# Four projection chunks as three fp32r products, and gelu's sigmoid two gates earlier

### What is the reference?

```python
proj = h @ w_in[l]                       # (256, 1024) @ (1024, 4804)
u, hq, hf, hi, hg, cq, ckv, kidx, widx, gates = jnp.split(proj, split_at, axis=-1)
# s5 branch: u -> ... -> y
y = jax.nn.gelu(y)
y = y * jax.nn.sigmoid(y @ w_glu + b_glu)
# mixing
g = jax.nn.sigmoid(gates).reshape(bsz, seq, 3, 1024)
mixed = g[:, :, 0] * y_ssm + g[:, :, 1] * y_hg + g[:, :, 2] * y_att
```

### What was edited?

Before the opening's products, ScalarE copies `hT` to `hT_h` (fp32r) and VectorE subtracts it to give `hT_l`. The chunks u, hq, hf and hv are each divided into a high part (ScalarE, into one of two places, `pT` or `kv`) and a low part (VectorE, written over the chunk's own slot), and each product becomes three. Apart from that, ScalarE's sigmoid for gelu goes from behind gates 9, 10 and 11 to between gates 9 and 10.

```diff
@@ scalar @@
+            def high_part(*name):
+                n, home = job_at[name], div_at[name][1]
+                act.wait_ge(raw_full[n % RAW], full_value[n])
+                act.activation(high[home], raw[n % RAW], ACT.Copy).then_inc(S("high_made"), 1)
...
             for l in range(DEPTH):
                 L = LAYER(l)
+                for g in range(4):
+                    taken(act, *(("xT", g) if l == 0 else ("hT", 0, 1, g)))
+                act.activation(hT_h, hT, ACT.Copy).then_inc(S("hT_high"), 1)
+                high_part("u", l)
+                high_part("hq", l)
...
                 evac(uT, ("u", l), by(256))
+                high_part("hf", l)
                 evac(hq, ("hq", l), by(256))
+                high_part("hv", l)
...
-                for c in range(9, 12):
-                    gate(c)
+                gate(9)
                 act.wait_ge(S("gelu_in"), L)
                 act.activation(ysig, yg, ACT.Sigmoid, scale=2 * math.sqrt(2 / math.pi)).then_inc(S("gelu_sig"), 1)
+                gate(10), gate(11)
@@ tensor @@
+            def parts(name, k):
+                m, home = div_at[name]
+                pe.wait_ge(S("low_made"), m + 1)
+                return [w[:, :].rearrange("p (k n) -> p k n", k=k) for w in (high[home], low[job_at[name] % RAW])]
+
+            def three(dst, left, right, x_left, start, stop):
+                ins = None
+                for i, (a, b) in enumerate(((0, 0), (1, 0), (0, 1))):
+                    ins = mm(dst, left[a] if x_left else left[b], right[b] if x_left else right[a], start and i == 0, stop and i == 2)
+                return ins
+
+            def by_column_3(name, x):
+                w = parts(name, KD)
+                b = bank_for(*name)
+                for m in range(2):
+                    for k in range(KD):
+                        ins = three(b[:, 256 * m:256 * m + 256], [wp[:, k, m * P:(m + 1) * P] for wp in w],
+                                    [xp[:, k, :] for xp in x], False, k == 0, k == KD - 1)
+                done(ins, *name)
...
+                pe.wait_ge(S("hT_low"), L)
                 for name in ("u", "hq", "hf"):
-                    by_column((name, l), (name, l))
-                by_token(("hv", l), ("hv", l), 256, hT)
+                    by_column_3((name, l), (hT_h, hT_l))
+                by_token_3(("hv", l), (hT_h, hT_l))
@@ vector @@
+            def low_part(*name):
+                n, (m, home) = job_at[name], div_at[name]
+                dve.wait_ge(S("high_made"), m + 1)
+                dve.tensor_tensor(low[n % RAW], raw[n % RAW], high[home].bitcast(F32), ALU.subtract
+                                  ).then_inc(S("low_made"), 1)
...
             for l in range(DEPTH):
                 L = LAYER(l)
+                dve.wait_ge(S("hT_high"), L)
+                dve.tensor_tensor(hT_l, hT, hT_h.bitcast(F32), ALU.subtract).then_inc(S("hT_low"), 1)
+                for name in ("u", "hq", "hf", "hv"):
+                    low_part(name, l)
                 dve.wait_ge(S("rms"), L)
                 dve.wait_ge(S("kid"), L)
```

More of the change, by code:

```diff
@@ L198, in hybrid_kernel @@
         bank_free = [S(f"bank_free{i}") for i in range(8)]
+        raw_at = arena[0]
         raw = [sb(f"raw{i}", [P, SLOT]) for i in range(RAW)]
@@ L227, in hybrid_kernel @@
         small_end = arena[0]
+        hT_at = arena[0]
         hT = sb("hT", [P, KD, T])
+        gates_at = arena[0]
         gates = sb("gates", [P, 24, T])
@@ L237, in hybrid_kernel @@
         qiT = sb("qiT", [P, 2, T])
+        kT_at = arena[0]
         kT = sb("kT", [P, 4, T])
@@ L262, in hybrid_kernel @@
         sp_ = [place(f"sp{i}", [P, 2, T], F32, arena[0] + 4096 + 2048 * i) for i in range(2)]
+        lq_at = arena[0]
         lq = [sb(f"lq{i}", [P, 2, T]) for i in range(2)]
@@ L308, in hybrid_kernel @@
         tab_tmp = [place("tab_tmp0", [P, STILES, P], F32, tmp_at), place("tab_tmp1", [P, STILES, P], F32, ffn_end)]
+        hT_h = place("hT_h", [P, KD, T], F32R, gates_at + 8192)
+        hT_l = place("hT_l", [P, KD, T], F32R, gates_at + 16384)
+        low = [place(f"low{i}", [P, SLOT], F32R, raw_at + 4 * SLOT * i) for i in range(RAW)]
+        high = {home: place("high_" + home, [P, SLOT], F32R, at)
+                for home, at in (("pT", ssm_base + 12288), ("kv", kT_at))}
         c_raw = place("c_raw", [P, 2, 2, SSM_N], F32, ssm_base)
@@ L332, in hybrid_kernel, with divided @@
         LAYER = lambda l: l + 1
+        def divided(l):
+            return ((("u", l), "pT"), (("hq", l), "kv"), (("hf", l), "pT"), (("hv", l), "kv"))
+        N_DIV = len(divided(0))
+        div_at = {name: (N_DIV * l + i, home) for l in range(DEPTH) for i, (name, home) in enumerate(divided(l))}
         def wide(ap, shape):
@@ L977, in chunk, with by_token_3 @@
                 return raw[n % RAW]
+            def parts(name, k):
[7 more added lines that the diff above has]
+                return ins
+            def by_token_3(name, x):
+                w = parts(name, KD)
+                b = bank_for(*name)
+                for tb in range(TB):
+                    for k in range(KD):
+                        ins = three(b[:, 256 * tb:256 * tb + 256], [xp[:, k, tb * P:(tb + 1) * P] for xp in x],
+                                    [wp[:, k, :] for wp in w], True, k == 0, k == KD - 1)
+                done(ins, *name)
+            def by_column_3(name, x):
+                w = parts(name, KD)
+                b = bank_for(*name)
+                for m in range(2):
+                    for k in range(KD):
+                        ins = three(b[:, 256 * m:256 * m + 256], [wp[:, k, m * P:(m + 1) * P] for wp in w],
+                                    [xp[:, k, :] for xp in x], False, k == 0, k == KD - 1)
+                done(ins, *name)
             def by_token(name, label, n, lhs, blocks=range(TB)):
```

### What did one profiled run look like?

How to read it: one execution, slowest core, us unless ns; L and a number is a source line. 1 busy time by engine, 2 the same in 40 slices (tenths; PEclk the granted TensorE clock), 3 DMA queues, 4 the chain that set the end, 5 groups by cost and what they waited for, 6 DMA issues and landing times.

```text
span 1752.7 us, 23113 instructions
## 1 busy us (share of the span) xinstructions
PE 1697.2 (97%) x8639; PEld 1431.9 (82%) x8639; DVE 1258.4 (72%) x1173; ACT 923.8 (53%) x822; POOL 263.1 (15%) x395
## 2 busy tenths in 40 slices
PE   8999999999999999899999999999999999999994
PEld 7787789999888778788888888888888888888873
DVE  1868145455346723589889899898898888898885
ACT  2114004434111410377777777777777777776772
POOL 6806200591400540100000000000000000000000
PEclk9999999999999999899999999999999999999997
DMA  8332337555434234499899899899899999998990
GB/s 272 116 126 79 120 122 260 178 185 187 127 114 134 79 120 144 146 369 364 331 367 377 318 368 378 317 374 376 319 372 343 346 377 333 357 372 326 367 364 37
DMA packets 228798, 454.06 MB, mean 259 GB/s; under 512 B 7322, under 2 KB 78028, under 8 KB 228732
## 3 DMA queue, kind: packets, MB, share of 16 engines
q1 hardware_dynamic: 227120, 448.33, 71.1%
q0 software_dynamic: 1504, 4.82, 0.9%
q10 hardware_dynamic: 108, 0.03, 0.0%
HBM read 452.09 MB, written 1.05 MB: 259 GB/s over the span
## 4 chain that ended last, share of the span: by engine, by line
PE 90%; DVE 5%; issue 2%; ACT 2%; POOL 1%; DMA 0%; DVEq 0%; POOLq 0%; SPq 0%; ACTq 0%
PE bank L957 83%; PE bank L1343 2%; PE bank L1410 1%; ACT split L763 1%; PE bank L1147 1%; PE bank L1157 1%; PE bank L1004 1%; DVE y_l L1813 1%; PE bank L1429 1%; POOL stat L624 0%; PE bank L1430 0%; DVE lk L1548 0%; PE bank L1196 0%; DVE h_t L1496 0%; DVE stat L1486 0%
## 5 line engine op out<-in xcount | busy, mean ns | idle before, releaser
L1482 DVE TENSOR_TENSOR split<-raw,split 128x2048 fp32r<-128x2048 f32 x336 | 768.5, 2291 | 110.9 <-ACT split L763 107.5
L763 ACT ACTIVATE split<-raw 128x2048 fp32r<-128x2048 f32 x336 | 645.3, 1923 | 233.2 <-PE bank L957 211.4
L957 PE MATMUL bank<-split,xe_h 128*128 128x512 f32 x1792 | 575.3, 393 | 1.1 <-DVE xe_l L1778 1.1
L957 PEld LDWEIGHTS bank<-split,xe_h 128*128 128x128 f32 x1792 | 337.1, 188 | 71.7 <-issue 1.4
L957 PE MATMUL bank<-split,xe_l 128*128 128x512 f32 x896 | 349.5, 390 | 0.0
L957 PE MATMUL bank<-split,et_h 128*128 128x512 f32 x896 | 285.6, 390 | 3.3 <-DVE et_l L1799 2.1
L957 PE MATMUL bank<-hT,raw 128*128 128x256 f32 x960 | 214.5, 383 | 0.0
L957 PEld LDWEIGHTS bank<-hT,raw 128*128 128x128 f32 x960 | 181.9, 191 | 29.8 <-issue 5.3
L957 PEld LDWEIGHTS bank<-split,et_h 128*128 128x128 f32 x896 | 168.2, 188 | 38.8 <-DVE et_l L1799 2.3
L957 PEld LDWEIGHTS bank<-split,xe_l 128*128 128x128 f32 x896 | 168.9, 189 | 33.6
L623 POOL TENSOR_SCALAR stat<-stat 128x1 f32<-128x1 f32 (+1 forms) x10 | 1.9, 194 | 1177.6 <-DVE stat L1490 1172.8
(11 more groups left out here) (331 smaller groups left out, 1763.4 us busy)
## 6 DMA issues: line engine op xcount, KB each, us to landing
raw<-in_moe_w_gate_dram SPq DMA_DIRECT2D x112, 1024.0 KB, 5.1
raw<-in_moe_w_up_dram SPq DMA_DIRECT2D x112, 1024.0 KB, 5.2
raw<-in_moe_w_down_dram SPq DMA_DIRECT2D x112, 1024.0 KB, 5.0
raw<-in_w_in_dram SPq DMA_DIRECT2D x36, 1024.0 KB, 5.1
raw<-in_ffn_w_gate_dram SPq DMA_DIRECT2D x11, 1024.0 KB, 5.1
raw<-in_ffn_w_up_dram SPq DMA_DIRECT2D x11, 1024.0 KB, 5.1
raw<-in_ffn_w_down_dram SPq DMA_DIRECT2D x11, 1024.0 KB, 5.0
raw<-in_w_o_dram SPq DMA_DIRECT2D x8, 1024.0 KB, 5.2
```

The costliest lines, as they stand in the source:

```text
L763: act.activation(whi[(N_SPLIT + j) % SPLIT], raw[s], ACT.Copy).then_inc(S("hi_full"), 1)
L957: ins = pe.matmul(dst, lhs, rhs, start=start, stop=stop)
L1482: dve.tensor_tensor(wlo[m], raw[s], whi[m].bitcast(F32), ALU.subtract).then_inc(S("lo_full"), 1)
```

### How long did it take before?

| | before |
|---|---|
| median of 3 runs | 1756.86 us |
| profiled execution, its own time | 1754.48 us |
| its span | 1752.7 us |
| mean granted clock of TensorE | 0.988 |
| TensorE busy | 1697.2 us (97%) |
| VectorE busy | 1258.4 us (72%) |
| ScalarE busy | 923.8 us (53%) |
| GpSimd busy | 263.1 us (15%) |
| bytes moved, mean rate | 454.06 MB, 259 GB/s |

### Faster or slower?

Run time went down by 1.3%.

| | before | after |
|---|---|---|
| median, measured together | 1755.92 us (4 runs, 1753.73 to 1757.0) | 1732.22 us (4 runs, 1731.61 to 1733.23) |
| ratio, 95% interval | | 0.9867, 0.9850 to 0.9884 |
| profiled execution, its span | 1754.48, 1752.7 us | 1731.61, 1729.8 us |
| mean granted clock of TensorE | 0.988 | 0.991 |
| TensorE, VectorE, ScalarE, GpSimd busy | 1697.2, 1258.4, 923.8, 263.1 us | 1683.2, 1276.0, 941.7, 273.9 us |

The account below looks back on a forecast made before the run. TensorE was taken to bound both changed places: 9.6 - 0.5 - 2.4 - 1.2 = 5.5 us from the chunks plus 5.0 us from the sigmoid, 10.5 us off 1756.86. Forecast 1746.4 us, range 1741 to 1752.

Parts of the forecast that it names:

- The chunks: Opening products u, hq, hf, hv of both layers: 5.76 us each instead of 6.96, so 9.6 us less for eight.
- Layer 1's start: Layer 1's chain hT high, hT low, u low (about 6.5 us) just about spans cq and kvi; charged 0.5 us.
- The level chain: VectorE's chain after hf comes 3.6 us earlier, not 4.8: charged 1.2 us per layer, 1.2 more in layer 0 for GpSimd.
- The low parts of hf and hv: VectorE's low parts, 2.29 us each, fit under the previous chunk's product with under 1 us to spare.
- The way to slower that was named: GpSimd in layer 0's opening stretches those low parts fourfold, TensorE held some 6 us: about 1764 us; slower given 0.04.
- The gelu output: TensorE's 2.5 us wait for yg in each layer goes with the sigmoid ahead of gates 10 and 11: 5.0 us.
- 4.1 us of charges: Taken off the chunks' 9.6 us: 0.5 for layer 1's start, 2.4 for the level chain, 1.2 for GpSimd in layer 0.

### Why was the prediction wrong?

The outcome: 23.7 us less, 1755.92 to 1732.22 us. The main cause is the chunks' shorter products: 9.5 us in the two profiled executions, whose spans differ by 22.9 us. Then come the waits for the gelu output, 5.6 us; a wait for VectorE's level chain in layer 0 that went, 3.6 us; a pause of VectorE at the kernel's end that went, 2.1 us; and a clock that fell less, 2.9 us on balance. Against them stands 0.7 us of a new wait. The two parts of the change were also run alone. The divided products gave 1743.07 beside 1757.45 us, 14.4 us; the sigmoid's move gave 1750.71 us, 6.7 us. That is 21.1 us in sum, and by the measured ratios the two multiply to 0.9870 where 0.9867 was measured for both.

**The chunks: right.** The prediction said 1.2 us for each of eight chunks, 9.6 us, from starts 0.36 us apart in the feed-forward part. The traces show 4.97 us in layer 0 and 4.55 us in layer 1, 9.5 us. The mechanism: the copies of u and hq out of their banks lie 6.90 us apart before and 5.65 us after, so 16 plain fp32 products of 128x256 took 6.90 us here and the three fp32r products for each of them 5.65 us.

**Layer 1's start: right, and small.** 0.5 us had been charged for hT and u divided late. Layer 1's four chunks gave 0.4 us less than layer 0's, all of it at u: from kvi to u it took 6.06 us in layer 1 and 5.66 us in layer 0.

**The level chain: wrong, and in its sign.** This is the step that failed. The prediction noted that TensorE already waited 3.5 us for the chain in layer 0 and that the chain would come 3.6 us earlier where TensorE came 4.8. It charged 1.2 us in each layer for that, plus 1.2 us for GpSimd. Of these 3.6 us, 0.7 us came, at the start of the chain in layer 0; nothing came in layer 1, where the chain had slack before. And 3.6 us came back instead.

The reason for both is GpSimd. Its cos and sin tables end in six operations of 128x1024 of about 2 us, and from 70.6 us on they lay on top of levels 5 and 6: a multiplication of VectorE that takes 0.42 us alone took 2.46 us there. After the change these six start at 80.2 us. With GpSimd's tables held back until the levels were done and nothing else changed, level 5's four multiplications fell from 8.2 to 1.7 us, the 3.5 us wait was gone and the kernel took 1753.06 us beside 1757.45 (ratio 0.9977, 0.9966 to 0.9987). With the chunks divided but TensorE multiplying plainly by the high part alone (the products with the low parts left out), so that the chain had no head start on TensorE, the 3.5 us were gone too, a wait of 1.1 us had come at level 7, and the time was 1752.84 us. In the full change level 7 runs 1.9 us earlier and the wide operations start 1.9 us later than there, and that wait is missing. So GpSimd put off carries the 3.6 us. What keeps a later wait away, as the two traces read, is VectorE being past level 7 when GpSimd's widest operations begin, and not an earlier start of the chain: it started at 47.80 us, only 1.4 us earlier than before.

That late start is the 0.7 us, and the prediction had its way wrong. It took the chain to start when hf ends, 3.6 us earlier. But VectorE first has to scale `cqs` with GpSimd's `stat`, and GpSimd had been put off by VectorE's low parts, so VectorE waited 3.0 us for it (VectorE's timeline before, then after):

```profile
36.95 0.88 DVE L1509 TENSOR_SCALAR cqs<-bank,stat 128x256 f32<-128x256 f32 x2 [27.56 <-POOL stat L674]
```

```profile
44.23 0.88 DVE L1584 TENSOR_SCALAR cqs<-bank,stat 128x256 f32<-128x256 f32 x2 [2.99 <-POOL stat L691]
```

The rows were there: in the trace before, the level chain's operations of one shape took 0.4 to 2.5 us each. The prediction took contention for a cost that grows, where it is a matter of which operations meet.

The traces show how they meet. Before, at level 5 (VectorE's timeline, then GpSimd's):

```profile
74.84 2.46 DVE L1550 TENSOR_TENSOR hR<-hR,hP 128x256 f32<-128x256 f32 x1
77.34 2.00 DVE L1552 TENSOR_TENSOR hP<-hP 128x256 f32<-128x256 f32 x1
```

```profile
74.61 2.42 POOL L602 TENSOR_TENSOR cos_t<-cos_t,tab_tmp 128x1024 f32<-128x1024 f32 x1
77.10 1.96 POOL L603 TENSOR_TENSOR sin_t<-cos_t,wpow 128x1024 f32<-128x1024 f32 x1
```

GpSimd's operation starts first, and VectorE's multiplication ends a quarter of a microsecond after it (74.61 + 2.42 = 77.03 us against 74.84 + 2.46 = 77.30 us): it waited for all of it. After the change the same thing is seen the other way round, at the low part of hT:

```profile
16.60 2.29 DVE L1577 TENSOR_TENSOR hT_l<-hT,hT_h 128x2048 fp32r<-128x2048 f32 x1 [7.21 <-ACT hT_h L805]
```

```profile
16.74 2.21 POOL L594 TENSOR_TENSOR sc<-sc 128x8 f32<-128x8 f32 x1
```

VectorE starts first, and GpSimd's operation of 128x8, which took 0.20 us before, takes 2.21 us and ends just behind VectorE's. In this way GpSimd's tables began at 44.2 us after the change and at 36.8 us before. The Trainium skill states the rule in "SBUF — State Buffer", section "SBUF: two separate sides": the port pair that VectorE and GpSimd share is an exclusive lock, which the one that starts first holds for the whole instruction, for a VectorE operation with two inputs in SBUF as well, if GpSimd's operation reads SBUF. The trace agrees: 0.42 us alone, 2.46 us beside an operation of 2.42 us.

**The low parts of hf and hv: right.** They were to fit under the product of the chunk before, by under 1 us. They took 2.3 to 2.4 us, and TensorE waited for none. The way to slower that was named, low parts stretched fourfold, did not come: GpSimd's operations were the ones to yield. Beside the low part of hv, which took 2.4 us, its four operations on `c_exp` took 3.3 us in place of 1.4.

**The gelu output: right, sized 0.6 us low.** Two waits of 2.5 us were to go. In layer 0 the wait was worth 2.8 us between the same two instructions. In layer 1 the step is 3.55 us, taken here as 2.8 us of the same wait and 0.7 us of clock. That makes 5.6 us, and no other wait took their place.

**The end of the kernel: a term that was not there.** VectorE paused for 2.14 us before its second addition to `h_t` near the end, and after the change it does not. The pause stands in all three traces without divided chunks (2.12 to 2.17 us) and in none of the four with them. With it, the divided products alone come to 9.5 + 3.6 - 0.7 + 2.1 = 14.5 us, beside 14.4 us measured. What brings the pause stays open.

**The clock: left out.** The prediction had no term for it. Before, the granted clock was 0.66 in a stretch of 5 us at 160 us and in another at 655 us; in the execution after it fell in neither place. That is worth 1.7 us at the first, and 0.7 and 0.95 us at the second. Around the router it fell in both: four stretches stood below full clock before (0.59, 0.50 and 0.54 from 710 us, 0.68 at 735 us) and three after (0.53, 0.50 and 0.60 from 690 us), and the step there is 1.4 us. At 1700 us it fell only after the change (0.66), which cost 1.9 us. On balance that is 2.9 us. The four runs of the change had a mean clock of 0.990 or 0.991 and lay within 1.6 us of each other. 18 runs of the kernel before had 0.984 to 0.989 and lay within 6.4 us, about 1.3 us for each 0.001 of clock. What remains open is why it falls where it does. With fillers in the waits for the gelu output it did not fall behind them, and the kernel was 15.8 us below the one before, against 14.4 us without fillers, but with overlapping intervals; and one run had a fall at 135 us, ahead of any of these fillers. That fewer waits keep the clock up is likely from this, and not shown.

The sum, then: 9.5 for the chunks, 3.6 for the chain's wait less 0.7, 5.6 for gelu, 2.1 for the pause and 2.9 of clock, 23.0 us in all, where the spans differ by 22.9 us. Without its 4.1 us of charges the forecast would have been 14.6 us. The charges that did not come, the chain's wait, the pause and the clock are what put the time outside the range.

### What carries over to other kernels?

Where a chain on VectorE shows the same shape at 0.4 us in one place and 2.5 us in another, look at what GpSimd does at that moment before charging for more work: moving either of them by a few microseconds can give back what the work costs and more (here 3.6 us against 0.7), and holding the less urgent one back is a one-line trial. Where TensorE is busy nearly all the time, count instructions by the spacing of their starts in a place that already runs the new form. Keep a term for the clock: stretches below full clock in a tuned kernel are time that a change can give back or take. And follow single instructions through both timelines to the very end: a gain that lies nowhere near the change shows only there.

### What did the runs show of the hardware that was not expected?

A kernel with 24 us more work on VectorE (1282.5 beside 1258.4 us busy) and 18 us more on ScalarE, and TensorE's products as many and as long, was faster: 1752.84 beside 1757.45 us. VectorE's pause of 2.1 us at the end of the kernel, for which the profile shows no wait, stood in three programs and was missing in four that differ from them some 1200 us earlier. The clock of TensorE falls at different places in executions of the same work: ahead of the router, at 160 and 655 us in the kernel before, and at 80, 145, 165 and 605 us in the one with the sigmoid moved, whose instructions were the same up to gate 9. In the stretch from 140 to 145 us of that one TensorE was busy all the time and no row of waits stood near, and the clock was 0.91 there and 0.50 in the next.
